# Long causal convolution on TensorE with eight phases of time in a stationary tile in place of four

**Profile.** How to read it: one execution, slowest core, us unless ns; L and a number is a source line. 1 busy time by engine, 2 the same in 40 slices (tenths; PEclk the granted TensorE clock), 3 DMA queues, 4 the chain that set the end, 5 groups by cost and what they waited for, 6 DMA issues and landing times.

```text
span 867.3 us, 14155 instructions; the slowest of 8 cores (857.3 to 867.3 us)
## 1 busy us (share of the span) xinstructions
PE 825.9 (95%) x4920; PEld 816.8 (94%) x4920; DVE 375.4 (43%) x689; ACT 242.7 (28%) x491; POOL 135.5 (16%) x191
## 2 busy tenths in 40 slices
PE   3899998999999999999999979999999999999995
PEld 1699998999999999999999968999999999999995
DVE  1346879572222222122266838587621232212237
ACT  2432346441111001112456212355311100111232
POOL 1000002430000000000351120106200000000142
PEclk9899999899999999999999999999999999999998
DMA  8518769053432353344742994660544345443515
GB/s 231 201 49 290 173 202 293 1 194 100 144 114 80 123 194 118 127 131 130 264 131 98 298 344 119 220 239 7 189 154 139 102 147 184 136 138 129 185 49 195
DMA packets 34229, 138.03 MB, mean 159 GB/s; under 512 B 3936, under 2 KB 14624, under 8 KB 25056
## 3 DMA queue, kind: packets, MB, share of 16 engines
q0 software_dynamic: 17712, 100.21, 35.4%
q1 hardware_dynamic: 16160, 36.38, 13.9%
q10 hardware_dynamic: 288, 0.52, 0.2%
HBM read 118.88 MB, written 10.03 MB: 149 GB/s over the span
## 4 chain that ended last, share of the span: by engine, by line
PE 87%; DMA 8%; DVE 2%; SPq 1%; issue 1%; ACT 1%; DVEq 0%; ACTq 0%; POOLq 0%
PE ps L335 75%; PE ps L354 5%; PE ps L370 5%; DMA xin<-xT 3%; DMA cbuf<-yfT 2%; DMA yT<-X 2%; DMA wsl<-w 1%; DVE X L658 1%; PE ps L320 1%; SPq L1103 1%; PE ps L383 1%; PE ps L379 0%; ACT L457 0%; ACT bcm L499 0%; SPq L1069 0%
## 5 line engine op out<-in xcount | busy, mean ns | idle before, releaser
L335 PE MATMUL ps<-hT,wsl 128*128 128x384 f32 (+1 forms) x2976 | 497.9, 327 | 2.5 <-DVE hT L651 2.3
L335 PEld LDWEIGHTS ps<-hT,wsl 128*128 128x128 f32 x2976 | 492.4, 189 | 5.1 <-issue 4.8
L335 PE MATMUL ps<-yfT,wsl 128*128 128x384 f32 (+1 forms) x1176 | 201.1, 330 | 4.2 <-DMA wsl<-w 4.1
L335 PEld LDWEIGHTS ps<-yfT,wsl 128*128 128x128 f32 x1176 | 198.6, 190 | 4.8 <-issue 4.8
L798 DVE TENSOR_TENSOR yfT<-ps,tmp 128x384 fp32r<-128x384 f32 (+1 forms) x132 | 70.5, 536 | 259.8 <-PE ps L335 256.6
L616 ACT ACTIVATE tmp<-ps 128x384 f32<-128x384 f32 (+1 forms) x132 | 62.2, 474 | 357.3 <-PE ps L335 357.3
L956 POOL DMA_DIRECT2D wsl<-w x69 | 37.9, 549 | 476.6 <-PE ps L335 465.1
L804 DVE TENSOR_TENSOR X<-X,ps 128x384 f32<-128x384 f32 (+1 forms) x96 | 50.5, 531 | 107.1 <-PE ps L335 82.7
L479 ACT ACTIVATE sq<-X 128x384 fp32r<-128x384 f32 (+1 forms) x96 | 47.0, 505 | 75.2 <-DVE X L804 51.7
L991 POOL TENSOR_TENSOR cvp<-cvp,sq 128x384 f32<-128x384 f32 (+1 forms) x48 | 47.6, 999 | 28.8 <-ACT sq L479 27.6
L354 PE MATMUL ps<-cbuf,yfT 128*128 128x288 f32 (+1 forms) x216 | 39.3, 341 | 7.8 <-DVE cbuf L704 4.2
(11 more groups left out here) (58 smaller groups left out, 428.0 us busy)
## 6 DMA issues: line engine op xcount, KB each, us to landing
wsl<-w POOLq DMA_DIRECT2D x69, 1024.0 KB, 6.3
wsl<-wd POOLq DMA_DIRECT2D x28, 704.0 KB, 4.7
X<-xT SPq DMA_DIRECT2D x10, 768.0 KB, 13.2
xin<-xT SPq DMA_DIRECT2D x8, 768.0 KB, 9.3
yT<-X SPq DMA_DIRECT2D x6, 768.0 KB, 14.8
yT<-X SPq DMA_DIRECT2D x8, 384.0 KB, 2.5
hT<-wd POOLq DMA_DIRECT2D x4, 704.0 KB, 7.9
cbuf<-yfT SPq DMA_DIRECT2D x16, 144.0 KB, 11.4
```

What stands on the lines that cost most here:

```text
L335: mm = e.matmul(ps[:, k, 0:n1 - n0], weights[:, (kc * mw + m) * 128:(kc * mw + m + 1) * 128], src(bi, kc), start=(kc == 0), stop=(kc == kc ...
```

**Starting point.**

| | before |
|---|---|
| time, median of 3 runs | 869.47 us (867.88 to 871.91) |
| profiled execution, span of its slowest core | 867.3 us |
| spans of its eight cores | 857.3 to 867.3 us |
| PE busy | 825.9 us (95%), 4920 matmuls |
| DVE busy | 375.4 us (43%) |
| ACT busy | 242.7 us (28%) |
| POOL busy | 135.5 us (16%) |
| convolution matmuls in the chain that ended last (L354) | 5% of the span |
| projections and FFN in that chain (L335 and L370) | 80% of the span |

**Computes.**

```python
def layer(x, hist_a, hist_b, ...):
    h = rmsnorm(x, g_mix)                       # x: tokens x 1024
    z = einsum('btd,dc->btc', h, w_in)          # 1024 -> 5 x 512
    b_gate, c_gate, v, glu_val, glu_gate = split(z, 5, axis=-1)
    conv_a, new_a = causal_dwconv(c_gate * v, hist_a, conv_a_w)     # 3 taps
    y_a = b_gate * conv_a
    u_b = glu_val * sigmoid(glu_gate)
    conv_b, new_b = causal_dwconv(u_b, hist_b, conv_b_w)            # 31 taps, 512 channels
    y_b = silu(layernorm(conv_b + conv_b_bias, ln_b_g, ln_b_b))
    x = x + einsum('btc,cd->btd', concatenate([y_a, y_b], axis=-1), w_out)
    h2 = rmsnorm(x, g_ffn)
    f = silu(h2 @ w_gate) * (h2 @ w_up)         # 1024 -> 2816
    return x + f @ w_down, new_a, new_b
# one layer, then a last rmsnorm; all in float32
```

**Patch.** The number of phases P goes from 4 to 8, so a stationary tile holds 16 channels x 8 phases. The shifts per tile (NM) go from 9 to 5, the tiles of channels per group from 16 to 32, and the columns of a convolution matmul from 288 to 144 in the first group and from 416 to 208 in the second (`cols` = N + S + NSEQ_S * SCOL = 112 + 16 + 16 x 5). The stationary buffers number eight, of 5 x 128 columns each. There are 8 transfers in and 8 back for each j in place of 4. The sample tokens have one time column each where they had two, so two of the small additions of the short convolution go. The host orders tokens, taps, biases and history to match.

```diff
-NMAX = 288
+NMAX = 144
-P = 4
-NM = 9
-HIST = 8
+P = 8
+QC = 128 // P
+NM = 5
+HIST = 4
 GROUPS = [
-    (0, 288, 0, [(0, 384), (384, 768), (768, 1152)]),
-    (288, 224, NEW, [(0, 384), (384, 768), (768, 1024)]),
+    (0, 144, 0, [(0, 384), (384, 768), (768, 1152)]),
+    (144, 112, NEW, [(0, 384), (384, 768), (768, 1024)]),
 ]
...
-        cw = [yfT[:, 8 + q, 0:NM * 128].rearrange("r (m k) -> r m k", m=NM) for q in range(3)]
-        cw.append(cbuf[:, CVO_END:CW_END].rearrange("r (m k) -> r m k", m=NM))
+        cwy = yfT[:, 8:11, :].rearrange("r c t -> r (c t)")
+        cwx = sb("cwx", [128, 3 * NM * 128], F32R)
+        cw = [cwy[:, q * NM * 128:(q + 1) * NM * 128].rearrange("r (m k) -> r m k", m=NM) for q in range(5)]
+        cw += [cwx[:, q * NM * 128:(q + 1) * NM * 128].rearrange("r (m k) -> r m k", m=NM) for q in range(3)]
...
             def conv(g, j):
...
-                for q in range(4):
+                for q in range(P):
                     w.wait_ge(*after("cw", g, j, q))
                     k = bank(("conv", g, j, q), ("convout", g, j, q))
                     for m in range(NM):
...
             def conv_evict(g, j):
...
-                for q in range(4):
+                for q in range(P):
                     w.wait_ge(*after("conv", g, j, q))
                     k = bank_of["conv", g, j, q]
-                    bias = pc(P_CBB + 4 * j + q)
+                    bias = pc(P_CBB + P * j + q)
...
                     if 9 <= i:
-                        build_conv_weights(g, 0, i - 9)
+                        build_conv_weights(g, 0, 2 * (i - 9))
+                        build_conv_weights(g, 0, 2 * (i - 9) + 1)
...
                     if j == 0:
-                        build_conv_weights(g, 0, 3)
+                        build_conv_weights(g, 0, 6)
+                        build_conv_weights(g, 0, 7)
...
                         for cj in range(1, 4):
-                            for q in range(4):
+                            for q in range(P):
                                 build_conv_weights(g, cj, q)
...
-            place = mask[:, :].rearrange("r (c p) -> r c p", p=P).unsqueeze(1).broadcast_to([128, NM, 32, P])
-            taps = wc[:, 4 * j + q, :, :].unsqueeze(2).broadcast_to([128, NM, 32, P])
+            place = mask[:, :].rearrange("r (c p) -> r c p", p=P).unsqueeze(1).broadcast_to([128, NM, QC, P])
+            taps = wc[:, P * j + q, :, :].unsqueeze(2).broadcast_to([128, NM, QC, P])
...
             def move_u(g, j):
...
-                for q in range(4):
-                    ends = [("u4_in", g, j)] if q == 3 else []
+                for q in range(P):
+                    ends = [("u4_in", g, j)] if q == P - 1 else []
                     e.dma_start(out=U4[:, u4_slot(j), q, HIST:HIST + W].bitcast(F32),
-                                in_=cbT[32 * q:32 * q + 32, j, 0:P * W].bitcast(F32)).then_inc(sem[name], hit(name, *ends, by=16))
+                                in_=cbT[QC * q:QC * q + QC, j, 0:P * W].bitcast(F32)).then_inc(sem[name], hit(name, *ends, by=16))
...
             def move_cb(g, j):
...
-                for q in range(4):
+                for q in range(P):
                     w.wait_ge(*after("convout", g, j, q))
-                    ends = [("cb_in", g, j)] if q == 3 else []
-                    e.dma_start(out=cbT[32 * q:32 * q + 32, j, 0:P * W].bitcast(F32),
+                    ends = [("cb_in", g, j)] if q == P - 1 else []
+                    e.dma_start(out=cbT[QC * q:QC * q + QC, j, 0:P * W].bitcast(F32),
                                 in_=cvo[:, j % 2, q, 0:W].bitcast(F32)).then_inc(sem[name], hit(name, *ends, by=16))
```

More of the change, by code:

```diff
@@ L46 @@
 P_CBB = 44
-NPARAM = 60
+NPARAM = 76
 GROUPS = [
-    (0, 288, 0, [(0, 384), (384, 768), (768, 1152)]),
-    (288, 224, NEW, [(0, 384), (384, 768), (768, 1024)]),
+    (0, 144, 0, [(0, 384), (384, 768), (768, 1152)]),
+    (144, 112, NEW, [(0, 384), (384, 768), (768, 1024)]),
 ]
@@ L187, in build_nc @@
     sth_d = dt_in("sth_in", [NSEQ_S, (KB - 1) * GW])
-    shist_d = dt_in("shist_in", [4, 128, 4 * NSEQ_S * SCOL])
+    shist_d = dt_in("shist_in", [4, 128, P * NSEQ_S * SCOL])
     cvs_d = dt_in("cvs_in", [128, 4 * (KA - 1) * NSEQ_S])
@@ L192, in build_nc @@
     par_d = dt_in("params", [128, NPARAM])
-    wc_d = dt_in("wc", [128, 16 * NM * P])
+    wc_d = dt_in("wc", [128, 4 * P * NM * P])
     mask_d = dt_in("mask", [128, 128])
@@ L214, in build_nc @@
         wsl = sb("wsl", [128, NSLOT, 2048], F32R)
[L216 to L220, removed]
-        cw = [yfT[:, 8 + q, 0:NM * 128].rearrange("r (m k) -> r m k", m=NM) for q in range(3)]
-        cw.append(cbuf[:, CVO_END:CW_END].rearrange("r (m k) -> r m k", m=NM))
+        U_END = NU4 * P * UCOLS
+        CVO_END = U_END + 2 * P * NMAX
+        U4 = cbuf[:, 0:U_END].rearrange("r (s q n) -> r s q n", s=NU4, q=P)
+        cvo = cbuf[:, U_END:CVO_END].rearrange("r (s q n) -> r s q n", s=2, q=P)
+        cwy = yfT[:, 8:11, :].rearrange("r c t -> r (c t)")
+        cwx = sb("cwx", [128, 3 * NM * 128], F32R)
+        cw = [cwy[:, q * NM * 128:(q + 1) * NM * 128].rearrange("r (m k) -> r m k", m=NM) for q in range(5)]
+        cw += [cwx[:, q * NM * 128:(q + 1) * NM * 128].rearrange("r (m k) -> r m k", m=NM) for q in range(3)]
         head = yfT[:, 8:10, :].rearrange("r c t -> r (c t)")[:, 0:2048]
-        uhl = sb("uhl", [128, 4, 4, HIST], F32R)
-        cvp = sb("cvp", [128, P * NMAX])
+        uhl = sb("uhl", [128, 4, P, HIST], F32R)
+        cvp = sb("cvp", [128, TGMAX])
         cvs = sb("cvs", [128, 4, KA - 1, NSEQ_S])
@@ L238, in build_nc @@
         par = sb("par", [128, NPARAM])
-        wc = sb("wct", [128, 16, NM, P])
+        wc = sb("wct", [128, 4 * P, NM, P])
         mask = sb("maskt", [128, 128])
@@ L521, in conv_evict @@
                     result_stored(w, after, g, U_END, CVO_END)
-                for q in range(4):
+                for q in range(P):
                     w.wait_ge(*after("conv", g, j, q))
                     k = bank_of["conv", g, j, q]
-                    bias = pc(P_CBB + 4 * j + q)
+                    bias = pc(P_CBB + P * j + q)
                     if S:
                         e.activation(cvo[:, j % 2, q, N:N + S].rearrange("r (k s) -> r k s", s=NSEQ_S),
-                                     ps[:, k, HIST + N + S:HIST + N + S + NSEQ_S * SCOL].rearrange("r (s k) -> r k s", k=SCOL)[:, 0:2, :],
+                                     ps[:, k, HIST + N + S:HIST + N + S + NSEQ_S * SCOL].rearrange("r (s k) -> r k s", k=SCOL)[:, 0:TS // P, :],
                                      AF.Identity, bias=bias, scale=1.0).then_inc(
@@ L668, in build_conv_weights @@
                     w.wait_ge(*after("down", g - 1, 1, 7, NB - 1))
-                    if q == 3:
-                        result_stored(w, after, g, CVO_END, CW_END)
                 e.tensor_tensor(*conv_weight_operands(j, q), ALU.mult).then_inc(sem["wq_done"], hit("wq_done", ("cw", g, j, q)))
@@ L685, in place_history @@
                 if j >= NU4:
-                    w.wait_ge(*after("conv", g, j - NU4, 3))
+                    w.wait_ge(*after("conv", g, j - NU4, P - 1))
                 elif g:
@@ L733, in short_conv @@
                 w.wait_ge(*after("ca2", g, j))
-                add(ca[:, W:], 1, cv[:, 0:3 * W], "ca1")
-                add(cap[:, 0, 1:N], 1, cvq[:, 3, 0:N - 1], "ca1b")
+                add(ca[:, W:], 1, cv[:, 0:(P - 1) * W], "ca1")
+                add(cap[:, 0, 1:N], 1, cvq[:, P - 1, 0:N - 1], "ca1b")
                 add(cap[:, 0, 0:1], 1, cvh[:, j, 1:2], "ca1c")
@@ L738, in short_conv @@
                     w.wait_ge(*after("hist_a_in"))
-                    add(cap[:, 0, N + NSEQ_S:W], 1, cvq[:, 3, N:N + NSEQ_S], "ca1d")
                     add(cap[:, 0, N:N + NSEQ_S], 1, cvs[:, j, 1, :], "ca1e")
                 w.wait_ge(*after("ca1", g, j))
-                add(ca[:, 2 * W:], 0, cv[:, 0:2 * W], "ca0")
+                add(ca[:, 2 * W:], 0, cv[:, 0:(P - 2) * W], "ca0")
                 w.wait_ge(*after("ca1e" if S else "ca1c", g, j))
-                add(cap[:, 0:2, 1:N], 0, cvq[:, 2:4, 0:N - 1], "ca0b")
+                add(cap[:, 0:2, 1:N], 0, cvq[:, P - 2:P, 0:N - 1], "ca0b")
                 add(cap[:, 0:2, 0:1], 0, cvh[:, j, :].rearrange("c (p o) -> c p o", o=1), "ca0c")
                 if S:
-                    add(cap[:, 0:2, N + NSEQ_S:W], 0, cvq[:, 2:4, N:N + NSEQ_S], "ca0d")
                     add(cap[:, 0:2, N:N + NSEQ_S], 0, cvs[:, j, :, :], "ca0e")
-                    e.tensor_copy(cvn[:, j, :, :], cvq[:, 2:4, N + NSEQ_S:W]).then_inc(sem["cvn_done"], hit("cvn_done", ("cvn", g, j)))
+                    e.tensor_copy(cvn[:, j, :, :], cvq[:, P - 2:P, N:W]).then_inc(sem["cvn_done"], hit("cvn_done", ("cvn", g, j)))
                 w.wait_ge(*after("ca0e" if S else "ca0c", g, j))
@@ L752, in short_conv @@
                     w.wait_ge(*after("cvn", g, j))
```

(30 more changed lines are left out.)

**Effect.** The kernel now needs 3.3% more time.

| | before | after |
|---|---|---|
| time, median | 870.04 us (867.88 to 871.91) | 898.75 us (897.27 to 959.12) |
| ratio | | 1.0332 [1.0312, 1.0353] |
| profiled execution, slowest core | 867.3 us | 897.3 us |
| first convolution stage, mean of 8 cores | 18.9 us | 29.7 us |
| second convolution stage, mean of 8 cores | 36.9 us | 51.5 us |

The ratios leave out runs in which a die stood at a lowered clock, and where too few were left none is given. The kernel is 28.7 us slower. A stage here runs on one core from the end of the projection matmuls ahead of the convolution to the start of those behind it, in the timeline of TensorE. The two stages together grew by 10.8 + 14.6 = 25.4 us; the median cores of the two dies grew by 27.7 and 24.3 us (861.5 to 889.2, 863.4 to 887.7). So nearly all of the loss lies in the two stages that the change touches.

The account below looks back on a forecast made before the run. TensorE was taken to set the time in both convolution stages; +21 us in the first and +23 us in the second on 869.5 summed to 914 us, predicted as 913 us, between 866 and 922.

Parts of the forecast that it names:

- Four passes at narrow widths: Both convolution stages: fp32 matmuls lose the one-pass rate, 253 and 360 ns each, adding 21 and 23 us; slower, chance 0.68.
- Columns plus 13 ns: Convolution matmuls at 0.42 ns a column plus 13 ns: 73 and 100 ns, 28 us in all replacing about 46.
- The case for "not slower": One-pass rate holds, VectorE sets both convolution stages, about 866 us; chances 0.14 faster, 0.18 within 0.5%.
- The transfers: Convolution stages: u waits (14.83 us in the chain) hide part; twice the transfers, about 0.62 us issue each, add some.
- VectorE's builds: Convolution stages: 24 of 32 builds behind earlier convolutions, 0.77 us each, 18.5 us a group; the limit at one pass.

**Why the prediction was right in direction and range, and wrong in its main step.**

The forecast was 913 us, slower, with a range of 866 to 922; the kernel takes 898.75 us beside 870.04, a ratio of 1.0332 [1.0312, 1.0353]. The direction and the range held, but the reason given for them did not, and that the time came near was luck.

**The main cause.** The loss is TensorE waiting on transfers, in the two stages in which it convolves, one in each group of tokens. The second stage grew from 36.9 to 51.5 us (mean of the cores) with TensorE's idle time up from 6.3 to 26.1 us, and the first from 18.9 to 29.7 with 6.8 us of idle time where there was none. With eight phases the same data move in pieces of half the size and in twice as many transfers. With the store of the u state cut to an eighth, the second stage of the changed kernel took 39.0 us and the ratio fell to 1.0194, so the store costs 12.5 us there; what it cost in the kernel before was not measured, so this is not all loss from its 80 B pieces. Put into the kernel before, 80 B pieces of the store lengthen that stage by 3.3 us, u in rows of 512 B by 4.8 us, and both by 9.8 of the 14.6 us. The rest, 4.8 us, is near the 4.3 us that a third result buffer and an earlier emptying of the first one took off the changed kernel's second stage, but that the two are the same is not shown. In the first stage ScalarE waited for a result buffer whose transfers stood in SyncE's queue behind eight issues of u, and TensorE for ScalarE; the same two changes to the result buffers took off 5.9 of the 10.8 us. What is left is a wait for u of the last channel set, whose eight issues then stand behind the transfers that empty the buffer, and the lowered clock after it. With store and buffers both changed the kernel stood at 1.0109 [1.0004, 1.0215] of the kernel before.

**Four passes at narrow widths: wrong.** The prediction held it likeliest that fp32 matmuls of 144 and 208 columns lose the one-pass rate and cost 253 and 360 ns, 40.5 and 57.6 us for the two stages. They cost 111 ns at the full clock at both widths (measured from start to start): 105 of them took 11.68 us in the changed kernel, and with the convolution of the kernel before cut into 144-column halves 288 took 31.9 us. At the full clock TensorE's matmuls thus got cheaper, 160 x 0.111 = 17.8 us for 19 in the first stage, and the same in the second, where 144 matmuls of 416 columns had held it for 30.8 us at a mean clock of 0.91. As measured, with the clock lowered after the waits, the time in which TensorE was not idle went from 18.9 to 22.9 us in the first stage and from 30.6 to 25.4 in the second. The Trainium skill, FP8 and Floating Point Precision, section TensorE Precision Notes, was the source of the four passes; no matmul here ran so.

**Columns plus 13 ns: wrong too.** The case for "not slower" took 73 and 100 ns, the columns at 0.42 ns and 13 ns more. There is a floor instead: 144 and 208 columns cost the same 111 ns, 256 cost 119 ns and 288 cost 133. As an estimate from the same 0.42 ns a column, the floor is met at some 235 columns, so the halving from 288 to 144 columns, with 160 matmuls for 144, could save 1.3 us in the first stage. The Trainium skill, TensorE: Matmul & The Clock Gate, section LDWEIGHTS (loading the stationary operand), puts a load of 128 columns at 128/1.2 = 107 ns; by that rule the floor is the load of the stationary tile, and the measured 111 ns from start to start agree with it. The trace's own record of one load lasts 192 ns (median), as the loads overlap. No run here changed the size of the stationary tile.

**The transfers: named, and mis-sized.** The prediction started from TensorE setting the time in both stages, with the waits for u hiding part of its work and the extra issues to "add some back". In place of that small term stand 19.8 us of idle time more in the second stage and 6.8 us in the first. It looked at the number of issues and not at the length of the pieces, nor at the state store at all, which the diff does not touch by name: its source pieces halve because P does. It also missed that ScalarE's two result buffers are emptied by the queue that issues u: eight issues of 0.6 us for channels 3 stood ahead of the transfers it waited for.

**The clock: left out.** After the wait in the first stage the granted clock was 0.50, 1.2 GHz, and the last 50 convolution matmuls cost 214 ns in place of 111, 5.1 us of the 10.8.

**VectorE's builds: right in size, and not the limit.** 0.77 us was foreseen for a build of a stationary tile and 18.5 us for the 24 of a group. Five builds in a row took 3.76 us in the changed kernel, which is 0.74 us from start to start at 0.82 us for one alone, and with the third result buffer the 24 builds of the first stage took 17.8 us on one core. They set neither stage of the changed kernel: TensorE's one wait in the first was for ScalarE, and in the second, its waits of over 2 us that a row puts down to a build ended right after VectorE had itself stood for u. Nor did they set the first stage with the third result buffer, where the last channels waited for u.

The forecast came near because 44 us of passes that do not exist stood in for 26.6 us of idle time that it did not sum. The extra cost was put on matmuls and lay in waits: that the two sizes are near is chance.

**What to carry to other kernels.**

When a layout puts more of a tensor on the partitions, count the length of the contiguous pieces of every transfer that touches it, also of those that the diff leaves as they are, and the issues ahead of each transfer that frees a buffer. Look for the floor of a narrow matmul before narrowing it: here the time fell down to 256 columns (119 ns), and 208 and 144 cost the same 111 ns. A row that says one engine waited for another is to be followed to what that engine stood for, and the named work's own end compared with the end of the wait; here 22 us "for VectorE" were a DMA, and so were 3.7 us with the third result buffer, where the build it needed had been done for 4 us.

**What the runs showed of the hardware that was not expected.**

- A matmul with four-byte operands and a 128 x 128 stationary tile has a floor of 111 ns at the full clock, equal at 144 and 208 columns, and of 214 ns at half the clock.
- 2048 pieces of 160 B to DRAM landed in 13.3 us, or in 12.4 us as eight transfers. 4096 of 80 B, as many bytes, took 17.0 us in the kernel before and 29.1 us in the changed kernel, where the DMA engines stood at a full share with 66 to 75 GB/s. The Trainium skill, DMA: Bandwidth & Descriptors, section Specifications, says that below 512 B a transfer is a read-modify-write; both sizes lie below, and what halving them costs is the runs' alone. Why the store took so much longer in the changed kernel than with the same pieces in the kernel before is open; with u in rows of 512 B as well, the kernel before landed them in 12.5 us, and the 160 B pieces in 10.4.
- Rows of 512 B in place of 1024 B inside SBUF lengthened the second stage by 4.8 us with the bytes unchanged. Whether that is the rows or the 16 issues more was not taken apart.
